# Feed-forward weights unsplit in plain fp32, up-projection with the weights stationary

## The edit

The 66 feed-forward blocks are no longer split; TensorE reads them as they land, in plain fp32. In the up-projection each 128 x 128 piece of a block is stationary and the 66 tokens of x2 move, so the result stands as channels by tokens: eight products a block, 352 in all, no copy and no turn of u. The scale 1/rms now has to come before: four sums of squares of h1, their sum, 1/rms, a diagonal matrix of it, and eight products of h1 with the diagonal that turn and scale h1 in one. In the down-projection a product of 64 stationary columns (the activations) by 512 moving ones is made for each half of the output, the second half on output partitions 64 to 127; 44 in all, and nothing to add at the end. The splits of x2 and of the activations, the extra buffers of upper parts and the interleaving of splits in the feed-forward stage go.

```diff
-    + [(f"up{i}", D, True) for i in range(4 * UPC)]
-    + [(f"dn{j}", D, True) for j in range(KF)]
+    + [(f"up{i}", D, False) for i in range(4 * UPC)]
+    + [(f"dn{j}", D, False) for j in range(KF)]
...
-            for b in range(POOL_ACT):
-                lower_upto(ffn_plan(b + 2, 2), 0)
-                pool.wait_ge(s_acthi, b + 1)
-                pool.tensor_tensor(act2[:, 2 * b:2 * b + 2, OWN:], act_f[b % 2][:, :, :],
-                                   act2[:, 2 * b:2 * b + 2, 0:OWN].bitcast(F32), ALU.subtract).then_inc(s_actlo, 1)
...
-            upper_upto(SPLIT_AT["up3"], 0)
+            upper_upto(len(SPLITS) - 1)
...
             rstd_of_parts(col(ST_TAIL + 3, WIN), col(ST_TAIL + 1, WIN), col(ST_TAIL + 2, WIN), (s_mixb, 1), (s_mixsq, 2),
                           s_rpost)
-            upper_upto(SPLIT_AT["up4"], 0)
             for q in range(4):
-                act.wait_ge(s_x2, q + 1)
-                t = slice(2 * q, 2 * q + 2)
-                sc.activation(x2hi[:, t, :], x2t[:, t, :], ACT.Copy).then_inc(s_x2hi, 1)
-                if q < 2:
-                    upper_upto(SPLIT_AT["up6"] if q == 0 else SPLIT_AT["up8"], 0)
-            act.wait_ge(s_h1, 4)
+                cols = slice(q * D // 4, (q + 1) * D // 4)
+                act.wait_ge(s_h1, q + 1)
+                sc.activation(junk[:, cols], h1[:, cols], ACT.Square, accum_out=col(ST_TAIL + 4 + q, WIN)).then_inc(s_h1sq, 1)
 
             act.dma_start(h1_own[:, :], h1[HALO:WIN, :]).then_inc(s_h1_own, 16)
-            done()
-            step(sc.activation(junk[:, :], h1[:, :], ACT.Square, accum_out=col(ST_TAIL + 4, WIN)))
-            done()
-            rstd(col(ST_TAIL + 5, WIN), col(ST_TAIL + 4, WIN), 1.0 / D, s_rff, WIN)
+            act.wait_ge(s_h1sum, 1)
+            rstd(col(ST_TAIL + 9, WIN), col(ST_TAIL + 8, WIN), 1.0 / D, s_rff, WIN)
             sc.preload_act_table(ACT.Tanh)
...
-            def u_copy(c):
-                act.wait_ge(*used(f"up{4 * c + 3}"))
-                act.wait_ge(s_rff, 1)
-                if c >= 2:
-
-                    act.wait_ge(s_ut, c - 1)
-                sc.activation(u_tm[c % 2][:, :], ps[0:WIN, 4 + c % 2, :], ACT.Copy,
-                              scale=col(ST_TAIL + 5, WIN)).then_inc(s_uc, 1)
...
+            for b in range(UPC):
+                value_tap(b)
+                act.wait_ge(s_fconv, b + 1)
+                sc.activation(th[b % 2][:, :, :], cv[b % 2][:, 0:2, :], ACT.Tanh).then_inc(s_fth, 1)
...
+            act.wait_ge(*used(f"dn{KF - 1}"))
+            for half in range(2):
+                if half:
+                    act.wait_ge(s_ygain, 1)
+                sc.activation(junk[0:OWN, half * BANK:(half + 1) * BANK], ps[half * OWN:(half + 1) * OWN, half, :],
+                              ACT.Square, accum_out=col(ST_LAST + half, OWN)).then_inc(s_ysq2, 1)
+            rstd_of_parts(col(ST_LAST + 4, OWN), col(ST_LAST + 1, OWN), col(ST_LAST + 3, OWN), (s_yb, 1), (s_ysq2, 2),
                           s_rlast)
...
-            lower_upto(SPLIT_AT["up3"], 0)
+            lower_upto(len(SPLITS) - 1)
...
-            def ffn_in_lower(q):
-                t = slice(2 * q, 2 * q + 2)
-                dve.wait_ge(s_x2hi, q + 1)
-                ve.tensor_tensor(x2lo[:, t, :], x2t[:, t, :], x2hi[:, t, :].bitcast(F32), ALU.subtract)\
-                    .then_inc(s_x2lo, 1)
-
-            residual(0)
-            residual(1)
-            ffn_in(0)
-            residual(2)
-            ffn_in_lower(0)
-            ffn_in(1)
-            residual(3)
-            ffn_in_lower(1)
-            for q in (2, 3):
+            for q in range(4):
+                residual(q)
+            dve.wait_ge(s_h1sq, 4)
+            ve.tensor_reduce(col(ST_TAIL + 8, WIN), stat[0:WIN, ST_TAIL + 4:ST_TAIL + 8], AX.X, ALU.add).then_inc(s_h1sum, 1)
+            dve.wait_ge(s_rff, 1)
+            ve.tensor_scalar(rstd_diag[:, :], ident[0:WIN, 0:WIN], col(ST_TAIL + 9, WIN), None, ALU.mult).then_inc(s_diag, 1)
+            for q in range(4):
                 ffn_in(q)
-                ffn_in_lower(q)
 
             def ffn_chunk(b):
 
-                dve.wait_ge(s_ut, b + 1)
+                dve.wait_ge(*used(f"up{4 * b + 3}"))
...
-                dst = cv[b % 2]
+                dst, out = cv[b % 2], act[:, 2 * b:2 * b + 2, :]
                 dve.wait_ge(s_fth, b + 1)
-                if b >= 2:
-                    dve.wait_ge(s_acthi, b - 1)
-                    dve.wait_ge(s_actlo, b - 1)
                 dve.wait_ge(s_fconv, b + 1)
-                step(ve.scalar_tensor_tensor(act_f[b % 2][:, :, :], th[b % 2][:, :, :], 1.0, dst[:, 0:2, :], ALU.add,
-                                             ALU.mult))
+                step(ve.scalar_tensor_tensor(out, th[b % 2][:, :, :], 1.0, dst[:, 0:2, :], ALU.add, ALU.mult))
                 done()
-                ve.tensor_tensor(act_f[b % 2][:, :, :], act_f[b % 2][:, :, :], dst[:, 2:4, :], ALU.mult)\
-                    .then_inc(s_actf, 1)
-
-            def act_lower(b):
-                if b == POOL_ACT:
-
-                    dve.wait_ge(s_actlo, POOL_ACT)
-                dve.wait_ge(s_acthi, b + 1)
-                ve.tensor_tensor(act2[:, 2 * b:2 * b + 2, OWN:], act_f[b % 2][:, :, :],
-                                 act2[:, 2 * b:2 * b + 2, 0:OWN].bitcast(F32), ALU.subtract).then_inc(s_actlo, 1)
-
-            for c in range(UPC + 2):
-                if c < UPC - 1:
-                    lower_upto(ffn_plan(c, 2), 0)
-                    if c >= 2 and c - 2 >= POOL_ACT:
-                        act_lower(c - 2)
-                if c == UPC:
-                    lower_upto(SPLIT_AT["dn6"], 0)
-                if 1 <= c <= UPC:
-                    ffn_chunk(c - 1)
-                    if c < UPC - 1:
-                        lower_upto(ffn_plan(c, 4), 0)
-                    if c >= UPC - 1:
-                        act_lower(c - 2)
-                        lower_upto(SPLIT_AT["dn5" if c < UPC else "dn10"], 0)
-                    gate(c - 1)
-                    if c >= UPC - 1:
-                        lower_upto(SPLIT_AT["dn10" if c < UPC else "dn17"], 0)
-            act_lower(UPC - 1)
-            lower_upto(len(SPLITS) - 1)
-
-
-            def add_parts(p):
-                bank, c0, c1 = PIECES[p]
-                dve.wait_ge(s_fold, p + 1)
-                ve.tensor_tensor(y_sum[:, c0:c1], ps[0:OWN, bank, 0:c1 - c0], fold[:, c0:c1], ALU.add).then_inc(s_ysum, 1)
-
-            def gain_piece(p):
-                _, c0, c1 = PIECES[p]
-                dve.wait_ge(s_ysum, p + 1)
-                step(ve.tensor_tensor(y_out[:, c0:c1], y_sum[:, c0:c1], gain_b[0:OWN, 1, c0:c1], ALU.mult))
-
-            add_parts(0)
-            add_parts(1)
-            gain_piece(0)
-            add_parts(2)
-            bias_of(col(ST_LAST + 3, OWN), col(ST_LAST, OWN), s_ysq2, s_yb)
-            gain_piece(1)
-
-            dve.wait_ge(s_ysq2, 2)
-            dve.wait_ge(s_yb, 1)
-            ve.scalar_tensor_tensor(col(ST_LAST + 3, OWN), col(ST_LAST + 1, OWN), 1.0 / D, col(ST_LAST + 3, OWN), ALU.mult,
-                                    ALU.add).then_inc(s_yb, 1)
-            gain_piece(2)
+                ve.tensor_tensor(out, out, dst[:, 2:4, :], ALU.mult).then_inc(s_actf, 1)
...
+            for b in range(UPC):
+                ffn_chunk(b)
+                gate(b)
+
+            dve.wait_ge(*used(f"dn{KF - 1}"))
+            for half in (1, 0):
+                cols, r = slice(half * BANK, (half + 1) * BANK), slice(half * OWN, (half + 1) * OWN)
+                if half == 0:
+                    bias_of(col(ST_LAST + 3, OWN), col(ST_LAST, OWN), s_ysq2, s_yb)
+                ve.tensor_tensor(y_out[:, cols], ps[r, half, :], gain_b[r, 1, cols], ALU.mult).then_inc(s_ygain, 1)
             dve.wait_ge(s_rlast, 1)
             dve.wait_ge(s_h1_own, 16)
-            done()
-            for _, c0, c1 in PIECES:
-                cols = slice(c0, c1)
+            dve.wait_ge(s_ygain, 2)
+            for half in range(2):
+                cols = slice(half * BANK, (half + 1) * BANK)
                 ve.scalar_tensor_tensor(y_out[:, cols], y_out[:, cols], col(ST_LAST + 4, OWN), h1_own[:, cols], ALU.mult,
                                         ALU.add).then_inc(s_y, 1)
...
-            def turn_h1(q):
-                pe.wait_ge(s_h1, q + 1)
+            pe.wait_ge(s_diag, 1)
+            for q in range(4):
                 for k in range(2):
                     c = (2 * q + k) * P
-                    ins = turn(ps[:, X2_BANKS[q], k * WIN:(k + 1) * WIN], h1[:, c:c + P], WIN)
+                    ins = mm(ps[:, X2_BANKS[q], k * WIN:(k + 1) * WIN], h1[:, c:c + P], rstd_diag[:, :], start=True, stop=True)
                 ins.then_inc(s_h1t, 1)
 
-            turn_h1(0)
-            turn_h1(1)
-
-            def turn_u(c):
-                pe.wait_ge(s_uc, c + 1)
+            for c in range(UPC):
                 if c >= 2:
```

(168 more changed lines are left out.)

## The program it belongs to

```python
h = h + rms_norm(mix, norm_mix_post)
hn = rms_norm(h, norm_ffn_pre)
u = causal_dwconv(hn @ w_up, conv_w, conv_b)      # 1024 -> 2 x 2816 channels, width 3
g, v = split(u, 2)
h = h + rms_norm((silu(g) * v) @ w_down, norm_ffn_post)   # 2816 -> 1024
```

## The kernel as it stood

| | |
|---|---|
| time, three runs | 393.9 us median (393.89 to 401.38) |
| span of the profiled execution, slowest core (its own device time is not given apart) | 390.0 us |
| spans of the 8 cores | 374.6 to 390.0 us |
| granted clock, median of the cores of each die | 0.899 and 0.890 |
| busy: TensorE, VectorE, ScalarE, GpSimd | 314.6, 290.3, 186.4, 176.5 us |
| busy from 290 to 350 us: TensorE, VectorE, ScalarE, GpSimd | 44.0, 59.1, 36.2, 46.4 of 60 us |
| VectorE, 11 chunks: convolution, gate | 31.0 us, 29.7 us |
| VectorE, lower parts of weights, after 240 us | 33 of them, 66.3 us |
| HBM traffic | 64.45 MB read |

### Its profile

One profiled execution on the slowest core, in us unless ns is written; L12 is line 12 of the kernel. 1 busy time (PEld: TensorE's weight loads), 2 busy tenths in 40 slices (PEclk: granted clock), 3 DMA queues, 4 the chain that ended last, 5 costly groups with the idle time before them and its releaser, 6 DMA issues.

```text
span 390.0 us, 4766 instructions; the slowest of 8 cores (374.6 to 390.0 us)
## 1 busy us (share of the span) xinstructions
PE 314.6 (81%) x1741; PEld 237.9 (61%) x1741; DVE 290.3 (74%) x396; ACT 186.4 (48%) x305; POOL 176.5 (45%) x99
## 2 busy tenths in 40 slices
PE   0679999889999999929799987299877877847873
PEld 0468889286666899829798754156444544436652
DVE  2994591846566116995967888948999999999994
ACT  3732921622553752212122776458475666462753
POOL 0893003202522400824302239709878777876640
PEclk9999999965899999968899999579988989698777
DMA  7964614641243231630605679769976868574001
GB/s 168 268 257 137 215 55 142 179 167 54 91 154 127 90 110 53 219 105 5 212 10 164 212 219 310 276 168 345 329 263 216 258 219 277 179 252 161 1 2 28
DMA packets 19177, 65.29 MB, mean 167 GB/s; under 512 B 2249, under 2 KB 2571, under 8 KB 19087
## 3 DMA queue, kind: packets, MB, share of 16 engines
q1 hardware_dynamic: 19073, 64.72, 51.7%
q10 hardware_dynamic: 80, 0.26, 0.2%
HBM read 64.45 MB, written 0.26 MB: 166 GB/s over the span
## 4 chain that ended last, share of the span: by engine, by line
DVE 41%; PE 39%; issue 10%; ACT 7%; DMA 2%; SPq 0%; DVEq 0%; ACTq 0%
DVE weights_lo L960 11%; DVE act L1307 6%; PE ps L1397 4%; PE ps L1399 4%; PE ps L1398 4%; DVE ffn_conv L1292 4%; DVE conv L1056 3%; DVE conv L1052 3%; PE ps L1384 3%; ACT weights_hi L626 3%; PE ps L1626 2%; PE ps L1405 2%; PE ps L1406 2%; PE ps L1407 2%; PE ps L1541 2%
## 5 line engine op out<-in xcount | busy, mean ns | idle before, releaser
L514 POOL TENSOR_TENSOR weights_lo<-block,weights_hi 128x1024 fp32r<-128x1024 f32 x48 | 128.4, 2685 | 89.1 <-ACT weights_hi L626 88.6
L626 ACT ACTIVATE weights_hi<-block 128x1024 fp32r<-128x1024 f32 (+2 forms) x107 | 105.8, 1035 | 7.2 <-DMA block<-w_kd_d 2.2
L960 DVE TENSOR_TENSOR weights_lo<-block,weights_hi 128x1024 fp32r<-128x1024 f32 (+2 forms) x61 | 101.7, 1691 | 9.7 <-ACT weights_hi L626 9.5
L1397 PE MATMUL ps<-x_hi,weights_hi 128*128 128x264 f32 (+1 forms) x208 | 63.7, 306 | 15.9 <-DVE weights_lo L960 9.7
L1398 PE MATMUL ps<-x_lo,weights_hi 128*128 128x264 f32 (+1 forms) x208 | 61.7, 297 | 0.0
L1399 PE MATMUL ps<-x_hi,weights_lo 128*128 128x264 f32 (+1 forms) x208 | 61.6, 296 | 0.0
L1405 PE MATMUL ps<-weights_hi,x_hi 128*66 128x512 f32 (+2 forms) x120 | 51.8, 432 | 3.0 <-DVE x_lo L1255 2.2
L1397 PEld LDWEIGHTS ps<-x_hi,weights_hi 128*128 128x128 f32 (+1 forms) x208 | 40.5, 195 | 18.8 <-DVE weights_lo L960 9.4
L1406 PE MATMUL ps<-weights_hi,x_lo 128*66 128x512 f32 (+2 forms) x120 | 50.1, 418 | 0.0
L1407 PE MATMUL ps<-weights_lo,x_hi 128*66 128x512 f32 (+2 forms) x120 | 49.4, 411 | 0.0
L1398 PEld LDWEIGHTS ps<-x_lo,weights_hi 128*128 128x128 f32 (+1 forms) x208 | 40.8, 196 | 0.1
(11 more groups left out here) (263 smaller groups left out, 550.9 us busy)
## 6 DMA issues: line engine op xcount, KB each, us to landing
block<-w_up_d SPq DMA_DIRECT2D x44, 512.0 KB, 6.9
block<-w_dn_d SPq DMA_DIRECT2D x22, 512.0 KB, 5.1
block<-w_out_d SPq DMA_DIRECT2D x16, 512.0 KB, 4.5
block<-w_z_d SPq DMA_DIRECT2D x8, 512.0 KB, 5.3
block<-w_xs_d SPq DMA_DIRECT2D x8, 512.0 KB, 3.8
x<-x_t_d SPq DMA_DIRECT2D x8, 264.0 KB, 7.7
block<-w_uq_d SPq DMA_DIRECT2D x4, 512.0 KB, 6.0
block<-w_q_d SPq DMA_DIRECT2D x4, 384.0 KB, 10.9
```

Of the source, the lines that this page charges most:

```text
L514: pool.tensor_tensor(lower_of(SPLITS[j]), block_of(SPLITS[j]), whi[part_at(j)][:, 0:w].bitcast(F32), ALU.subtract).then_inc(s_lop, 1)
L626: sc.activation(whi[part_at(j)][:, 0:w], block_of(SPLITS[j]), ACT.Copy).then_inc(s_hi, 1)
L960: ve.tensor_tensor(lower_of(SPLITS[j]), block_of(SPLITS[j]), whi[part_at(j)][:, 0:w].bitcast(F32), ALU.subtract).then_inc(s_lov, 1)
L1397: mm(out, hi[:, w], xhi[:, k, c0:c1], start=k == 0, stop=False)
```

## Timing with the edit

New time over old: 1.0935, so slower.

The kernel takes 434.98 us (median of four runs; 431.74 to 437.68) against 393.89 us before. Counting only runs in the faster of the chip's two states, it takes 1.0935 times as long, 95% interval 1.0792 to 1.1078. The forecast was 455 us, 428 to 498.

A forecast was written before the change was run, and what follows sets the result against it. The prediction took TensorE alone as the path, with the up-projection at 1.2 GHz: start 248 + up-projection 156 + down-projection 40 + end 7 + outside the span 4 = 455 us, range 428 to 498.

The forecast's parts named there:

- VectorE's remaining work: Feed-forward stage: convolution and gate stay on VectorE and hide under TensorE, which alone forms the new path.
- 60.7 us of convolution and gate: VectorE work kept in the feed-forward stage: 5.5 us for each of 11 chunks, hidden under TensorE.
- 16 products of the same shape: Existing plain fp32 products in 32 records: 0.44 us a product on core 6, 0.22 on core 5.
- the lower clock: Up-projection: TensorE at 1.2 GHz after its idle stretch before the residual, so 0.44 us a product.
- The strongest rival: Clock rises soon after up-projection begins: about 80 us, down-projection 20, kernel near 362 us; chance of faster 0.14.
- start of the up-projection: Time at which TensorE begins the up-projection: about 248 us, without splits in the way.
- up-projection: First feed-forward products on TensorE: 352 at 0.44 us each, 156 us.
- down-projection: Last feed-forward products on TensorE: 44 with 512 columns, about 0.9 us each, taken as 40 us.
- end: Rest of the span after the down-projection: 7 us.
- outside the span: Kernel time not within the profiled span: 4 us.
- pairs side by side at the full clock: Down-projection case: 20 us; with the clock back up, the kernel takes 435 us.
- pairs in turn at the full clock: Down-projection case: products one after another, about 0.9 us each, 40 us; the case taken for 455 us.

## Looking back

### Why the prediction was right

**The main cause.** The change moved the feed-forward stage from VectorE to TensorE, and TensorE does the new up-projection at 1.2 GHz: 704 records (two a product), 0.213 us apart, 150.2 us. With 22 otherwise useless products put into the idle 5 us ahead of it, and nothing else altered, TensorE entered the up-projection at 2.4 GHz, stayed there, did it in 78.6 us, and the kernel took 356.3 us instead of 431.7 (both in the profiled run). So the low clock costs 75 us, of which 71.6 us are in the up-projection; without that cost the change is a gain of some 38 us on the 393.9 us of the kernel before.

**The path.** The prediction said that VectorE's remaining work would hide under TensorE and that TensorE alone would be the path. It is so: from the start of the up-projection to the end of the down-projection the chain holds only TensorE, without a gap, and VectorE is busy 3 to 6 of every 20 us. The prediction counted 60.7 us of convolution and gate on VectorE, as before the change; the convolution took 31.1 us, as before, but the gate 6.4 instead of 29.7. GpSimd idles in this stage now; whether that is why was not tested, and as the work is hidden it cost the forecast nothing.

**The clock.** The prediction took the pace of the up-projection from 16 products of the same shape, earlier in the kernel before, which ran half as fast on cores at 1.2 GHz as on cores at 2.4 GHz, and whose clock stayed down although TensorE was busy. It took the lower clock because TensorE idles before the up-projection. So it was: all eight cores idled 4.9 us, entered at 1.2 GHz and stayed there for 150 us. How long they would stay was a guess that came true, for the kernel before had shown the low clock under this form for only 6.7 us, and only on five of its eight cores. The strongest rival, that the clock rises soon after the start and the kernel ends near 362 us, did not happen in this kernel. It happened in another: with 66 token columns moved twice in each product the clock was up about 5 us after the start, and the kernel took 362.3 us.

The Trainium skill, TensorE: Matmul & The Clock Gate, Part 1, says that the throttled clock is the default and that activity releases it. This trace agrees for the idle stretch (granted clock 0.80, then 0.50) and for the down-projection (back to 1.00). It does not agree for the up-projection: TensorE and its loads show no idle time for 150 us, and the clock stayed at 0.50. Here the measurement decides: a busy TensorE in the profile is no sign that its clock will come up.

**What sets a record.** With half of the token columns the up-projection took 150.1 us, so moving 66 tokens is hidden, and the loads of 128 stationary columns, busy all the time, are left to set the pace. No run changed the size of a load, but an earlier stretch of the changed kernel has smaller ones: 16 plain fp32 records with 66 stationary and 64 moving columns (66 rows deep instead of 128) stand 0.060 us apart at granted clock 1.00, where 128 stationary and 66 moving columns stood 0.112 us apart (704 records in the 78.6 us above). With the moving columns nearly equal, the load makes the difference. That is at 2.4 GHz; at 1.2 GHz it stays a step by elimination.

The Trainium skill, TensorE: Matmul & The Clock Gate, LDWEIGHTS (loading the stationary operand), says that a load's time scales with its columns. The 0.060 and 0.112 us agree. Its formula, which has no clock in it, would give, as an estimate, 107 ns for 128 columns; measured were 213 ns apart at 1.2 GHz and 112 ns at 2.4 GHz in plain fp32.

**The terms of the sum.** The profiled run (431.7 us) against the forecast:

| term | forecast | measured |
|---|---|---|
| start of the up-projection | 248 | 252.1 |
| up-projection | 156 | 150.2 |
| down-projection | 40 | 21.3 |
| end | 7 | 6.3 |
| outside the span | 4 | 1.8 |
| sum | 455 | 431.7 |

The one term that was far off is the down-projection. The forecast named 20 us for pairs side by side at the full clock and took 40, the case of pairs in turn at the full clock, which was the middle of its three. Pairs side by side are what happened: with both halves on one column tile the stage took 40.1 us, with two 21.3. In both the clock came back some 4 to 5 us into it on the slowest core; with the products added ahead of the up-projection, so that it began at the full clock, the changed form took 19.1 us. The Trainium skill, TensorEngine Tiling (Array Packing), Key Properties, says that different tiles can load and multiply in parallel; the 40.1 against 21.3 us agree. The forecast's own figure for that case, 435 us, is the measured median; that it fits so closely is chance, for the terms that make it up were off by 4 us one way and 6 the other.

These two smaller errors nearly cancel. The 32 records from which the pace was taken start over 6.7 us, 0.216 us apart, which the prediction rounded up to 0.22, and its 352 x 0.44 is 155, not 156; in the long run the records stood 0.213 us apart. The start was 4 us later than forecast and no earlier than before. With the splits gone the four steps of the residual took 1.7 us on VectorE instead of 6.7, but the new steps took that back: 2.8 us for the squares, 1/rms and the diagonal matrix, and 3.7 us for the eight products with it at 1.2 GHz.

### What to carry to other kernels

This chain of products, with 128 stationary and 66 moving columns, cost what its loads cost: 0.112 us a record at 2.4 GHz and 0.213 at 1.2. Before you write such a chain, look up which clock such products had where the kernel already has them, and what TensorE does just before the new ones. If they follow an idle stretch, try filling it: 5 us of discarded products were worth 75 us here. After such a change read the granted clock by stretches before looking for waits, since a TensorE that is busy without a gap looks the same at either clock.

### What the runs showed of the hardware that was not expected

- TensorE ran 150 us without idle time in the profile and stayed at 1.2 GHz, on all eight cores; with the same products started at 2.4 GHz it stayed at 2.4 GHz for 79 us, on all eight. The same stream of products ran at whichever clock it began with.
- Doubling the moving columns of every product, with the same loads, brought the clock up and cut the stage from 150.2 to 81.5 us.
- Two products on two column tiles ran side by side in plain fp32, though each shows as two records: 40.1 us on one tile, 21.3 us on two, both with some 4 to 5 us at the lower clock.
- Gate steps of the same shapes took VectorE 6.4 us in all instead of 29.7, and one step of the residual 0.48 us instead of 1.6 on average, once the splits were gone. No run tested why.
